# The combining stage as 32 product slots, with row tiles added two token tiles ahead, six row buffers, and the spare expert passes in the middle of the others

## What was changed

It has three parts. (1) The 18 passes run in the order `seq`: experts 0 to 11, spare 16, expert 12, spare 17, experts 13 to 15; buffers of weights, rows and results go by position in that order, and GpSimd's gathers for the spare passes wait for the buffer that the position brings. (2) The embedding's weights and `p` are loaded by GpSimd at the end of `pool_B`, when position 15 (expert 13) has ended and its weight buffer is free, no longer after the last pass; the buffers of stage C move for it, and `overflow` uses other ring buffers. (3) Stage C is a loop of 32 slots, one for each token tile and output chunk; row tiles 0 to 7 (two token tiles) are added ahead of slot 0, tiles 8 to 11 in slots 0 to 3, and 12 to 15 in slots 8 to 11. In a slot the engines also do, by the functions `rows_at`, `squares_at`, `rms_at` and `xn_at`, a share of the next token tile's norm. Row buffers are six; GpSimd issues the gathers of row tiles 0 to 13 ahead of slot 0's add. The transposes have two PSUM banks of their own, the sum of squares one, the products five.

The passes' other functions (`trans`, `gate_up`, `down`, the copies) only change `e` for the position. Of the three combining functions only the new text is shown; the old one stands above.

```diff
+NGB = 6
...
-        d_gb = [sig(f'd_gb{i}', 16) for i in range(3)]
+        d_gb = [sig(f'd_gb{i}', 16) for i in range(NGB)]
...
-        ptb = at("ptb", [128, 2, S_LEN], BF16, ARENA + 20480)
-        xgC = at("xgC", [128, NC8, S_LEN], BF16, ARENA + 28672)
-        gb = at("gb", [128, 3, 2, D], F32, ARENA + 61440)
-        sgc = at("sgc", [128, 3, TT], F32, ARENA + 86016)
-        tc_ = at("tc", [128, 3, TT], F32, ARENA + 92160)
-        gbr = Ring(book, 'gb', 3)
+        ptb = at("ptb", [128, 2, S_LEN], BF16, ARENA + 126592)
+        xgC = at("xgC", [128, NC8, S_LEN], BF16, ARENA + 24576)
+        gb = at("gb", [128, NGB, 2, D], F32, ARENA + 57344)
+        sgc = at("sgc", [128, 3, TT], F32, ARENA + 106496)
+        tc_ = at("tc", [128, 3, TT], F32, ARENA + 112640)
...
+        seq = [*range(NE - 4), NE, NE - 4, NE + 1, NE - 3, NE - 2, NE - 1]
...
-        def sp_load_w(l, e):
+        def sp_load_w(l, n):
+            e = seq[n]
             i, free = ringr.take(l, e)
+            if e >= NE:
+                return
...
+            for n, e in enumerate(seq):
+                if n + 2 < NEX:
+                    sp_load_x(l, n + 2)
...
+                if n + NBR < NEX:
+                    sp_load_w(l, n + NBR)
...
+            G.wait_ge(*pe_dn.at(l, seq[NEX - 3], tiles_of[seq[NEX - 3]] - 1, 1))
+            for c in range(NC8):
+                G.dma_start(out=wpg[:, c, :], in_=w_pg[l].rearrange("(c p) n -> p c n", p=128)[:, c, :]).then_inc(*d_wc.up())
+            G.dma_start(out=wpp[:], in_=w_pp[l].rearrange("(c p) n -> p c n", p=128)).then_inc(*d_wc.up())
+            for c in range(2):
+                G.dma_start(out=ptb[:, c, :], in_=pT[l].rearrange("(c p) t -> p c t", p=128)[:, c, :]).then_inc(*d_wc.up(l, c))
...
+        NS = NTT * NC8
+        def slot_of(i):
+            return 8 * (i // 4 - 2) + i % 4
+        def rows_at(s):
+            return [i for i in range(8, 16) if slot_of(i) == s]
+        def squares_at(s):
+            tt, j = (1, s) if s < 4 else (2 + (s - 4) // 8, (s - 4) % 8)
+            return [(tt, 2 * j), (tt, 2 * j + 1)] if j < 4 and tt < NTT else []
+        def rms_at(s):
+            return 1 if s == 4 else s // 8 + 1 if s % 8 == 0 and 8 <= s < 8 * (NTT - 1) else None
+        def xn_at(s):
+            tt, j = s // 8 + 1, s % 8
+            if tt >= NTT or s < 5:
+                return []
+            if tt == 1:
+                return [(1, c) for c in ((0, 1, 2), (3, 4, 5), (6, 7))[j - 5]]
+            return [(tt, c) for c in ([], [0], [1], [2], [3], [4], [5], [6, 7])[j]]
         def pool_C(l):
-            G.wait_ge(*pe_dn.at(l, NEX - 1, 0, 1))
...
+            def gather(i):
+                b, free = gbr.take(l, i)
+                if free:
+                    G.wait_ge(*free)
+                for k in range(2):
+                    G.indirect_dma_start(gb[:, b, k, :], None, ysd, bass.IndirectOffsetOnAxis(slots[:, i, k:k + 1], 0)
+                                         ).then_inc(*d_gb[b].up(l, i, k))
+            for i in range(8 + NGB):
+                gather(i)
+            for s in range(NS):
+                tt, co = s // 8, s % 8
+                G.wait_ge(*dv_tc.at(l, tt, co))
+                G.tensor_tensor(out=h[:, co, tts(tt)], in0=h[:, co, tts(tt)], in1=tc_[:, tcr.slot(l, tt, co), :],
+                                op=ALU.add).then_inc(*po_h.up(l, tt, co))
+                tcr.done((l, tt, co), po_h)
+                for i in rows_at(s):
+                    if i + NGB < 16:
+                        gather(i + NGB)
...
         def pe_C(l):
+            def rows(i):
+                T.wait_ge(*dv_cb.at(l, i, 'sum'))
+                for q in range(2):
+                    b, free = psr.take('cb', l, i, q, of=(5, 6))
                     if free:
                         T.wait_ge(*free)
+                    for c4 in range(4):
+                        c = q * 4 + c4
+                        mm = T.transpose(PS[b][:, c4 * 128:(c4 + 1) * 128], gb[:, gbr.slot(l, i), 0, c * 128:(c + 1) * 128], ident)
+                    mm.then_inc(*pe_cb.up(l, i, q))
+                gbr.done((l, i), pe_cb)
+            def ones_sum(tt, c):
+                if c == 0:
+                    b, free = psr.take('norm', 'C', l, tt, of=(7,))
                     if free:
                         T.wait_ge(*free)
+                T.wait_ge(*act_sq.at('C', l, tt, c))
+                T.matmul(PS[psr.slot('norm', 'C', l, tt)][:], lhsT=ones_bf[:], rhs=sq[:, sqr.slot('C', l, tt, c), :], start=c == 0,
+                         stop=c == NC8 - 1).then_inc(*pe_sq.up('C', l, tt, c))
+                sqr.done(('C', l, tt, c), pe_sq)
+            for i in range(4):
+                rows(i)
+            for c in range(NC8):
+                ones_sum(0, c)
+            for i in range(4, 8):
+                rows(i)
+            T.wait_ge(*d_wc.at(l, 1))
+            for s in range(NS):
+                tt, co = s // 8, s % 8
+                if co == 0:
+                    T.wait_ge(*dv_xn.at('C', l, tt, NC8 - 1))
+                b, free = psr.take('pg', l, tt, co, of=(0, 1, 2, 3, 4))
+                if free:
+                    T.wait_ge(*free)
+                for k in range(NC8):
+                    mm = T.matmul(PS[b][:], lhsT=wpg[:, k, co * 128:(co + 1) * 128], rhs=xgC[:, k, tts(tt)], start=k == 0,
+                                  stop=k == NC8 - 1)
+                mm.then_inc(*pe_pl.up(l, tt, co, 'g'))
+                b, free = psr.take('pp2', l, tt, co, of=(0, 1, 2, 3, 4))
+                if free:
+                    T.wait_ge(*free)
+                for k in range(2):
+                    mm = T.matmul(PS[b][:], lhsT=wpp[:, k, co * 128:(co + 1) * 128], rhs=ptb[:, k, tts(tt)], start=k == 0,
+                                  stop=k == 1)
+                mm.then_inc(*pe_pl.up(l, tt, co, 'p'))
+                if s:
+                    for t1_, c in squares_at(s - 1):
+                        ones_sum(t1_, c)
+                for i in rows_at(s):
+                    rows(i)
         def act_C(l):
+            def scaled(i):
+                b = gbr.slot(l, i)
+                A.wait_ge(*d_gb[b].at(l, i, 1))
+                A.activation(out=gb[:, b, 0, :], in_=gb[:, b, 0, :], func=AF.Copy,
+                             scale=wcomb[:, 0, i:i + 1]).then_inc(*act_gb.up(l, i))
+            def square(tt, c):
+                i, free = sqr.take('C', l, tt, c)
+                if free:
+                    A.wait_ge(*free)
+                A.wait_ge(*dv_cb.at(l, tt * 4 + 3, c // 4))
+                A.activation(out=sq[:, i, :], in_=h[:, c, tts(tt)], func=AF.Square).then_inc(*act_sq.up('C', l, tt, c))
+            for i in range(4):
+                scaled(i)
+            for c in range(NC8):
+                square(0, c)
+            scaled(4)
+            scaled(5)
+            act_rms(('C', l, 0), dv_xn.at('B', l, NTT - 1, NC8 - 1))
+            for i in range(6, 10):
+                scaled(i)
+            for s in range(NS):
+                tt, co = s // 8, s % 8
+                if rms_at(s) is not None:
+                    act_rms(('C', l, rms_at(s)), dv_xn.at('C', l, rms_at(s) - 1, NC8 - 1))
+                for i in rows_at(s + 2):
+                    if i >= 10:
+                        scaled(i)
+                for t1_, c in squares_at(s):
+                    square(t1_, c)
+                i, free = sgcr.take(l, tt, co)
+                if free:
+                    A.wait_ge(*free)
+                A.wait_ge(*pe_pl.at(l, tt, co, 'g'))
+                A.activation(out=sgc[:, i, :], in_=PS[psr.slot('pg', l, tt, co)][:], func=AF.Sigmoid
+                             ).then_inc(*act_gt.up(l, tt, co))
+                psr.done(('pg', l, tt, co), act_gt)
         def dv_C(l):
+            def summed(i):
+                b = gbr.slot(l, i)
+                V.wait_ge(*act_gb.at(l, i))
+                V.scalar_tensor_tensor(out=gb[:, b, 0, :], in0=gb[:, b, 1, :], scalar=wcomb[:, 1, i:i + 1],
+                                       in1=gb[:, b, 0, :], op0=ALU.mult, op1=ALU.add).then_inc(*dv_cb.up(l, i, 'sum'))
+            def added(i):
+                for q in range(2):
+                    V.wait_ge(*pe_cb.at(l, i, q))
+                    hv = h[:, q * 4:q * 4 + 4, i * 128:(i + 1) * 128]
+                    V.tensor_tensor(out=hv, in0=PS[psr.slot('cb', l, i, q)][:].rearrange("p (a b) -> p a b", b=128), in1=hv,
+                                    op=ALU.add).then_inc(*dv_cb.up(l, i, q))
+                    psr.done(('cb', l, i, q), dv_cb)
+            def normed(tt, c):
+                if c == 0:
+                    V.wait_ge(*act_rstd.at('C', l, tt))
+                V.scalar_tensor_tensor(out=xgC[:, c, tts(tt)], in0=h[:, c, tts(tt)], scalar=P('g_ple', l * 8 + c), in1=rstd[:],
+                                       op0=ALU.mult, op1=ALU.mult).then_inc(*dv_xn.up('C', l, tt, c))
+            summed(0)
+            for i in range(4):
+                if i < 3:
```

(33 more changed lines are left out.)

187 lines of the change are left out of this document (43 added, 144 removed).

## The program it belongs to

```python
def hier_moe(xn, ...):      # 2048 tokens, 16 experts, each token goes to 2 of them with weights w0, w1
    for e in range(N_EXPERTS):
        hdn = jax.nn.silu(xf @ w_gate[e]) * (xf @ w_up[e])
        y = y + combine[:, e:e + 1] * (hdn @ w_down[e])
...
h = h + hier_moe(rms_norm(h, g_ffn[i]), ...)
ple_gate = jax.nn.sigmoid(rms_norm(h, g_ple[i]) @ ple_w_gate[i])     # 1024 x 1024
h = h + ple_gate * (p[i] @ ple_w_proj[i])                            # 256 x 1024
```

## Baseline

| | us |
|---|---|
| median of 3 runs | 2764.35 (2752.59 to 2926.36) |
| the profiled execution: its own time | 2765.79 |
| its span on the slowest core, core 3 | 2764.6 |
| spans of the eight cores | 2744.7 to 2764.6 |
| TensorE busy with matmuls | 1980.8, 72% of the span |
| VectorE, ScalarE, GpSimd busy | 868.0, 837.6, 387.9 |

### Its profile

The page is one execution under the profiler, slowest core; times in us unless marked ns, Lnnn a source line. Parts: engine busy times, 40 slices in busy tenths (PEclk is TensorE's granted clock), DMA queues, the critical chain, the costliest instruction groups (busy, mean ns, idle before and its releaser), DMA issues.

```text
span 2764.6 us, 34341 instructions; the slowest of 8 cores (2744.7 to 2764.6 us)
## 1 busy us (share of the span) xinstructions
PE 1980.8 (72%) x11120; PEld 1008.9 (36%) x11120; DVE 868.0 (31%) x1887; ACT 837.6 (30%) x1386; POOL 387.9 (14%) x467
## 2 busy tenths in 40 slices
PE   3999992852379995467577787877894369994456
PEld 1344440310145553233143444434431245552223
DVE  1321103431433321443422223232234433331433
ACT  2311015221122221333544445444502122221333
POOL 0010003210300002143000000000101210012143
PEclk9999995875689997577678889878897689997577
DMA  9899999995169997411237675674873169997343
GB/s 222 178 130 155 136 143 143 124 153 136 69 205 295 313 316 194 133 61 62 23 44 102 81 94 81 86 91 75 107 119 125 61 198 320 321 312 197 116 127 117
DMA packets 125932, 412.23 MB, mean 149 GB/s; under 512 B 34864, under 2 KB 34992, under 8 KB 101168
## 3 DMA queue, kind: packets, MB, share of 16 engines
q0 software_dynamic: 64352, 188.76, 43.2%
q1 hardware_dynamic: 60816, 220.06, 25.0%
q10 hardware_dynamic: 576, 1.05, 0.1%
HBM read 427.39 MB, written 205.78 MB: 229 GB/s over the span
## 4 chain that ended last, share of the span: by engine, by line
PE 61%; DMA 11%; DVE 9%; issue 7%; ACT 6%; POOL 2%; SPq 1%; DVEq 0%; another core or an unknown queue 0%; ACTq 0%; POOLq 0%
PE ps L867 9%; PE ps L549 8%; PE ps L1561 6%; PE ps L879 5%; PE ps L1433 4%; PE ps L537 4%; DMA xt<-xsd 4%; DMA gb<-ysd,slots 3%; PE ps L1586 3%; PE ps L789 3%; PE ps L1654 3%; PE ps L1673 2%; PE ps L1624 2%; DMA xsd<-xrow,slots 2%; PE ps L1629 2%
## 5 line engine op out<-in xcount | busy, mean ns | idle before, releaser
L867 PE MATMUL ps<-xTT,ring 128*128 128x384 bf16 (+1 forms) x2304 | 354.8, 315 | 6.3 <-DMA ring<-w,ov 3.9
L867 PEld LDWEIGHTS ps<-xTT,ring 128*128 128x128 bf16 x2304 | 216.4, 99 | 143.4 <-issue 7.4
L1561 PE MATMUL ps<-xgD,wh 128*128 128x512 bf16 x512 | 165.9, 483 | 95.2 <-DVE q L1768 76.5
L1742 ACT ACTIVATE pt<-ps,cst_s 128x512 bf16<-128x512 f32 (+1 forms) x352 | 192.5, 586 | 130.8 <-PE ps L1629 74.2
L549 PE MATMUL ps<-glu,dg 128*128 128x512 bf16 x992 | 217.4, 382 | 6.3 <-DVE dg L639 6.3
L1415 PE MATMUL ps<-cst_s,gb 128*128 128x128 f32 x256 | 62.1, 424 | 205.3 <-DVE gb L1476 205.3
L424 PE MATMUL ps<-sq,ones_bf 128*128 128x512 bf16 x160 | 85.5, 560 | 143.7 <-ACT sq L441 81.4
L879 PE MATMUL ps<-ring,hdn 128*128 128x512 bf16 x800 | 181.3, 383 | 3.9 <-DVE hdn L1178 3.9
L486 POOL DMA_DIRECT2D w<-w_moe x96 | 49.9, 520 | 939.0 <-PE ps L1654 562.2
L441 ACT ACTIVATE sq<-h 128x512 bf16<-128x512 f32 x192 | 113.3, 623 | 224.8 <-PE ps L792 131.2
L1178 DVE TENSOR_TENSOR hdn<-ps,sgs 128x384 bf16<-128x384 f32 (+1 forms) x144 | 75.9, 528 | 301.8 <-PE ps L867 279.2
(11 more groups left out here) (214 smaller groups left out, 2616.3 us busy)
## 6 DMA issues: line engine op xcount, KB each, us to landing
w<-w_moe POOLq DMA_DIRECT2D x96, 1024.0 KB, 29.9
ring<-w SPq DMA_DIRECT2D x96, 1024.0 KB, 16.4
ysd<-ysb SPq DMA_DIRECT2D x96, 512.0 KB
xt<-xsd SPq DMA_DIRECT2D x32, 768.0 KB, 17.3
xsd<-zt SPq DMA_DIRECT2D x16, 1024.0 KB, 6.9
ysd<-zt SPq DMA_DIRECT2D x9, 1024.0 KB, 128.7
yT<-h SPq DMA_DIRECT2D x32, 256.0 KB, 2.7
h<-xT SPq DMA_DIRECT2D x28, 256.0 KB, 18.6
```

Of the source, the lines that this page charges most:

```text
L867: mm = T.matmul(PS[b][:, 0:n], lhsT=wsl(l, e, j, k, hc * 128, 128), rhs=xTT[:, e % 2, k, 0:n], start=k == 0, stop=k == NC8 - 1)
L1561: mm = T.matmul(PS[i][:], lhsT=wh[:, b, j, k, :], rhs=xgD[:, k, tts(tt)], start=k == 0, stop=k == NC8 - 1)
L1742: ex = A.activation(out=pt_[:, s, a:z], in_=PS[psr.slot('s', hh, i)][:, a:z], func=AF.Exp, bias=cst[:, CO['ab'] + hh * 17 + d:CO['ab'] + h ...
```

## Measured

Change in run time: -3.7%.

The changed kernel takes **2660.3 us** (median of 4, 2650.7 to 2667.6) against 2767.4 (median of 4) of the kernel before in the same comparison: ratio 0.963, 95% interval 0.957 to 0.968. The forecast was 2632 us with a range of 2585 to 2690: the time lies in the range, 28 us above the forecast. In some kernels, the one before among them, a few executions ran with a lower clock on one die; they are left out of the ratios, and where they pull a median up, the lowest time or the range of the others is given instead, with the phases of the profiled execution.

A forecast was written before the change was run, and what follows sets the result against it. Stage C was taken as bound by a chain of steps, one engine at a time, the experts by DMA. 2765.8 less 130 (stage C) and 2.5 (experts) gave 2633, forecast as 2632 us against the median; range 2585 to 2690.

The forecast's parts named there:

- (a): Stage C, last pass to first row tile landed: 15 us per layer, ends 11 and 25, against 35.3 before.
- (b): Stage C, first row landed to first slot: 39 us per layer, ends 30 and 47.
- (c): Stage C, the 32 slots: 113 us per layer, ends 88 and 145.
- The sign given for it: Profile after, slots: TensorE's waits for VectorE's `xgC` or sums summing to some 20 us.
- Stage B: The experts' passes: 5.5 us gained in layer 1, 3 lost in layer 0, net 2.5 us less.
- (d): After the last slot: GpSimd's add, layer 1's stores and stage D's start stay as they are, 0 us.
- Slots at TensorE's pace: Slots: rows and sums at full clock, norms hidden, 90 us, another 46 us less, 2586; chance 0.17.
- VectorE held by GpSimd's adds: Slots: GpSimd's adds hold VectorE's sums and norm products, 39 us per layer in place of 5; 2700; chance 0.11.
- DMA gives it back: Head and passes: no early load hidden, 20 us more per layer, passes stall another 10; 2692; chance 0.13.
- Weights late: Passes, both layers: four weight loads come 24 us late each, 96 us per layer; 2824; chance 0.02.
- Change without effect on the row chain: Stage C: row tiles gate each slot, 100.7 us chain stays, only head 20 us shorter per layer; 2725; chance 0.04.

The follow-up runs named there:

- short adds: The changed kernel with GpSimd adding 8 columns of a slot in place of 512; 2638.2 us in one run, beside 2660.8 of the changed kernel.
- two tiles: The combined kernel with 8 expert casts placed otherwise: three behind each of the first two token tiles' scatters, two (and embedding's input) among the passes; ratio 0.948.
- combined: The changed kernel with spare passes last, 8 casts behind routing's scatters, embedding's input loaded after routing, layer 1's embedding weights from a bf16 copy; 2623.8 us.

## Looking back

### Why the prediction was right, and where it was wrong

- **(a), last pass to first row landed: right.** 15 us said, 13.3 measured in layer 0. The early loads are hidden in the passes; undone, the heads grow by 16 to 17 us, near the 20.3 that this term promised (35.3 to 15).
- **(b), to the first slot: right.** 39 us said, 39.7 measured in layer 0; (a) + (b) 54 against 52.5 and 53.1. Inside it two small misses cancel: the first norm product came 27.1 us after the first row tile, not 24.8, and the first slot 12.6 us after that, not 14.2.
- **(c), the slots: the sum 4 us high, the terms less exact than the sum.** 113 said, 109 measured. TensorE's own work with the slower clock: 88 + 6 = 94 said, 89 measured as busy time. Its waits: 10 + 4 + 5 = 19 said, 18.7 measured on core 5 in layer 0. Among these, slot 9's row is 4.27 us, 4 said. The tile edges are 7.70 + 2.42 + 1.55 = 11.7, but 6.6 with short adds: the norms alone are put too high at 10, and GpSimd beside VectorE, 7.3 and 6.7 measured, too low at 5. The sign given for it, waits for `xgC` or sums of some 20 us, came out at 11.7, all for `xgC`.
- **The Trainium skill's rule**, SBUF — State Buffer, "Who interferes with whom", that such a pair exclude each other for a whole instruction: the trace agrees, the longest sum being 1.25 us over its median of 1.28, about GpSimd's whole add, where the row of the kernel before had shown only 0.88. All of what GpSimd's adds cost the slots is 7 us a layer and not the rival's 39.
- **Stage B: the step that failed.** It said 5.5 us gained in layer 1, 3 lost in layer 0, 2.5 less together; measured 9.7 and 11.4 more, some 21, which is most of the miss of 28. The gain was there: no wait for a spare pass's weights is left. But "what is late next" was answered with the weights' window of 23 us alone, and the rows were put at nothing. They stand behind the weights on SyncE's queue and landed 20.8 us after their issue around the spare passes, where TensorE wanted them after 17.0; among full passes the window is 24.2. The trace of the kernel before had the number: in layer 1's passes rows took this long to land (KB each, median us),

```profile
xt<-xsd SPq DMA_DIRECT2D x16, 768.0 KB, 16.9
```

and in layer 0's 24.3. Layer 0's upper end of 20 us covers its 9.7; for layer 1 the prediction had only a gain.
- **(d), nothing after the slots: wrong by 8 us**, some 6 of them in the last attention head, which runs at a lower clock on most cores, not the same ones in two executions.
- **The sum.** Stage C gave 137 by the phases, 130 said; less 21 and 8, and plus 4 us from the start of the experts, which the change doesn't touch: 111 by the phases, 113 by the spans. So 7 us too little in stage C and those 4 us made up for part of stage B's miss: that the total is as near as 28 us is partly luck. The median of the runs stands another 10 us above the profiled execution (2650.7), where for the kernel before the two agreed within 2.
- **The rivals.** Slots at TensorE's pace (90 us): no, 109. VectorE held by GpSimd's adds: in kind yes, in size 7 of 39. DMA gives it back: (a) did not stay at 35, but its second half, 10 us of stalls in the passes, came, by the order and not by the loads. Weights late: no; rows were. Change without effect on the row chain: no, went.

### What to carry to other kernels

When a short pass is moved between long ones, list every load that used the long pass as cover, rows as well as weights, and set each one's time to landing against the time that is left to it. Read how full DMA is in the very stretch that is to take a load: the embedding's loads cost nothing in one that stood at 0.77, and casts that filled the first passes to 1.00 in two tiles paid 26 of 30 us back. A long wait of one engine for a queue (42 us in routing here) is worth reading before the stage that one means to change. A row buffer is worth its space where the in-order engine that waits for it has other work behind that wait: three buffers fewer cost 29 to 31 us a layer.

### What was not expected of the hardware

- A MB on GpSimd's queue, which casts or gathers, took 0.422 x 2650 / 188.8 = 5.9 us of all 16 DMA engines, one on SyncE's 3.0, both by the rows of the queues above. In stretches with DMA at 1.00 it shows as 165 GB/s ahead of routing, where the casts run, and 324 in the passes of two tiles. The Trainium skill, DMA: Bandwidth & Descriptors, "Issuing engines are not separate DMA queues", says that the DMAs of all engines run on the same 16 engines and interleave. The runs agree: with two casts and the embedding's input issued by GpSimd among layer 0's passes (two tiles), TensorE had 23.0 us of gaps ahead of the transposes, by the median of the cores, most of them waits for rows that SyncE loads, against 1.6 in combined. And 3.5 MB of casts added to GpSimd's queue ahead of routing moved the start of the experts by 36.5 us, more than the 21 us of engine time that they take by the estimate above.
- The last attention head takes 67.9 to 79.5 us as the granted clock in it goes from 0.85 to 0.66, in one execution of one kernel, and on other cores in the next.
